# A decoder layer on eight cores: the up projection by seven block products, and the down projection's stores and last block reordered

**Profiler page.** One profiled execution on the slowest core, in us unless ns is written; L12 is line 12 of the kernel. 1 busy time (PEld: TensorE's weight loads), 2 busy tenths in 40 slices (PEclk: granted clock), 3 DMA queues, 4 the chain that ended last, 5 costly groups with the idle time before them and its releaser, 6 DMA issues.

```text
span 3439.2 us, 51443 instructions; the slowest of 8 cores (3421.2 to 3439.2 us)
## 1 busy us (share of the span) xinstructions
PE 3274.3 (95%) x19364; PEld 1634.8 (48%) x19364; DVE 1502.3 (44%) x2532; ACT 923.8 (27%) x2145; POOL 185.3 (5%) x315
## 2 busy tenths in 40 slices
PE   5998999999999989999999999999999997999995
PEld 2554454454454444445555555555444443444442
DVE  3525677677676745542222222222044444234445
ACT  2314555555555533321111111111200001100001
POOL 1000000010010011110000000000000000000000
PEclk9999999999999999999999999999999998999998
DMA  9339537857582164595766663371242335433244
GB/s 204 124 64 139 76 55 95 101 70 91 77 100 36 47 207 161 170 145 92 112 107 108 109 103 72 72 171 47 68 171 94 127 122 194 155 113 110 84 138 162
DMA packets 276942, 386.30 MB, mean 112 GB/s; under 512 B 45822, under 2 KB 237822, under 8 KB 264204
## 3 DMA queue, kind: packets, MB, share of 16 engines
q0 software_dynamic: 150336, 112.66, 28.5%
q1 hardware_dynamic: 126364, 270.35, 23.7%
HBM read 409.86 MB, written 132.12 MB: 158 GB/s over the span
## 4 chain that ended last, share of the span: by engine, by line
PE 88%; DMA 4%; DVE 4%; ACT 2%; issue 1%; SPq 1%; DVEq 0%; POOL 0%; ACTq 0%; POOLq 0%
PE bank L1154 27%; PE bank L1276 26%; PE bank L669 17%; PE bank L1059 6%; PE bank L440 5%; PE bank L713 2%; ACT Sm L808 2%; DMA x1b<-x1d 2%; PE bank L745 1%; PE bank L690 1%; DVE nm L894 1%; DMA wa<-w_in 1%; DVE Sm L891 1%; DVE Pn L906 1%; DMA wd<-wdb 1%
## 5 line engine op out<-in xcount | busy, mean ns | idle before, releaser
L1276 PE MATMUL bank<-wd,un 128*128 128x512 bf16 x4352 | 942.6, 380 | 24.3 <-DMA wd<-wdb 20.7
L1154 PE MATMUL bank<-hT,wu 128*128 128x436 bf16 (+1 forms) x5120 | 944.4, 348 | 4.0 <-DVE og L1114 4.0
L669 PE MATMUL bank<-hT,ring 128*128 128x512 bf16 (+1 forms) x3840 | 750.1, 350 | 3.0 <-DVE tb L917 1.6
L1154 PEld LDWEIGHTS bank<-hT,wu 128*128 128x128 bf16 x5120 | 501.2, 98 | 446.5 <-issue 7.7
L1276 PEld LDWEIGHTS bank<-wd,un 128*128 128x128 bf16 x4352 | 426.2, 98 | 540.7 <-issue 29.6
L1323 DVE TENSOR_TENSOR facc<-bank,facc 128x512 f32<-128x512 f32 x476 | 325.1, 691 | 515.7 <-PE bank L1276 515.7
L1184 DVE TENSOR_TENSOR ut<-rt 128x436 bf16<-128x436 f32 (+1 forms) x320 | 195.8, 612 | 742.4 <-ACT rt L1167 735.2
L669 PEld LDWEIGHTS bank<-hT,ring 128*128 128x128 bf16 x3840 | 337.0, 99 | 333.2 <-issue 12.7
L1167 ACT ACTIVATE rt<-bank 128x436 f32<-128x436 f32 (+1 forms) x320 | 170.7, 534 | 771.4 <-PE bank L1154 771.4
L808 ACT ACTIVATE Sm<-Sm,nm 128x257 f32<-128x257 f32 x544 | 270.0, 498 | 311.3 <-DVE nm L894 311.3
L1302 ACT ACTIVATE djunk<-facc 128x2048 bf16<-128x2048 f32 x17 | 32.5, 1910 | 809.6 <-DVE facc L1323 809.6
(11 more groups left out here) (102 smaller groups left out, 1476.2 us busy)
## 6 DMA issues: line engine op xcount, KB each, us to landing
wd<-wdb SPq DMA_DIRECT2D x16, 4096.0 KB, 17.4
ud<-ut SPq DMA_DIRECT2D x64, 544.0 KB, 4.0
wdb<-w_down POOLq DMA_DIRECT2D x32, 1024.0 KB, 23.3
wu<-w_up POOLq DMA_DIRECT2D x32, 1024.0 KB, 18.6
un<-ud SPq DMA_DIRECT2D x32, 1024.0 KB, 6.3
ring<-w_in POOLq DMA_DIRECT2D x24, 1024.0 KB, 14.3
x1d<-xo SPq DMA_DIRECT2D x17, 1024.0 KB, 6.9
x1b<-x1d SPq DMA_DIRECT2D x17, 1024.0 KB, 7.4
```

The source lines that it names most:

```text
L669: ins = nc.tensor.matmul(out, lhsT=ring[:, slot(n), k, cl * 128:(cl + 1) * 128], rhs=hT[:, k, tok], start=(k == 0), stop=(k == 15))
L1154: ins = nc.tensor.matmul(bank[n % 6][:, 0:w], lhsT=wu[:, fp % NW, k, f * 128:(f + 1) * 128], rhs=hT[:, k, t0:t0 + w], start=(k == 0), stop ...
L1276: ins = nc.tensor.matmul(bank[m % 8][:], lhsT=un[:, i % 3, k, (b - b0) * 128:(b - b0 + 1) * 128], rhs=wd[:, n % 2, k, q * 512:(q + 1) * 51 ...
```

**Old kernel.**

| What | Value |
|---|---|
| Time, median of 3 runs | 3453.15 us (3448.64 to 3609.28) |
| Profiled execution, its own time | 3440.31 us |
| Its span, slowest core | 3439.2 us (cores 3421.2 to 3439.2) |
| Mean granted TensorE clock | 0.987 of full speed |
| TensorE (PE) busy | 3274.3 us, 95% |
| VectorE (DVE) busy | 1502.3 us, 44% |
| ScalarE (ACT) busy | 923.8 us, 27% |
| DMA, all queues | 386.30 MB, mean 112 GB/s |
| Up projection | 1489.3 us to 2436.2 us |
| Down projection's matmuls | 2436.2 us to 3401.7 us |

**Reference program.**

```python
def decoder_layer(x, attn_fn, u_hist, pos0, ...):
    h = rmsnorm(x, norm_attn_pre)
    q, k, v, u, ga, gp = split_proj(h, w_in)
    a, k_state, v_state = attn_fn(q, k, v)
    p, u_state = pool_branch(u_hist, u, pos0, w_pool, pool_scale)
    mixed = jax.nn.sigmoid(ga) * a + jax.nn.sigmoid(gp) * p
    x = x + rmsnorm(jnp.einsum('btd,de->bte', mixed, w_out), norm_attn_post)
    h2 = rmsnorm(x, norm_mlp_pre)
    f = jnp.einsum('btf,fd->btd', jnp.square(jax.nn.relu(jnp.einsum('btd,df->btf', h2, w_up))), w_down)
    x = x + rmsnorm(f, norm_mlp_post)
    return x, k_state, v_state, u_state
# D_MODEL = 2048, D_FF = 8192
```

**Change tried.** The pieces of `w_up` are cut to four buffers and the token tiles to 364, 362 and 362 tokens of each token half. The first two pieces are computed as before, with these tiles, and beside them VectorE makes sums of the token halves (T1, T2, T4, and T3 in place in `hT`). From the third piece on, the two halves of the output features, of the input features and of the tokens form 2 by 2 blocks, and four output blocks come from seven block products of 8 matmuls each. VectorE makes four weight sums a piece; ScalarE copies partial sums out of a bank while TensorE goes on adding to the same bank; VectorE adds the parts and applies relu and square. The first slice of `wd` is loaded in four parts into the room of the `w_up` buffers. In the down projection a block is finished one block after its sum instead of two, the last block of a tile behind the first block of the next step; the store of such a block is issued one step later. The very last block is finished in pieces and stored in two halves.

```diff
-UP_TILES = [(0, 436), (436, 436), (872, 436), (1308, 436), (1744, 432)]
+HALF = NTOK // 2
+UP_TILES = [(0, 364), (364, 362), (726, 362)]
+PLAIN = 2
 NW = 5
+NU = 4
...
+    hs = U("hs", [128, 3, 8, HALF], BF16)
+    ws0 = U("ws0", [128, 4, 8, 128], BF16)
+    ev = U("ev", [128, 2, 3, 364], F32)
...
+    Z = Place(nc, ring_at, end)
+    wd0 = Z("wd0", [128, 8, D], BF16)
+    wd1 = Z("wd1", [128, 8, D], BF16)
     gmlp = Z("gmlp", [128, D], F32)
-    Z.at = ring_at + 2 * 8192
-    un = Z("un", [128, 3, 8, 512], BF16)
     x1b = Z("x1b", [128, 2, D], F32)
...
+    assert Z.at <= un0_at
+    Z.at = un0_at
+    un0 = Z("un0", [128, 8, 512], BF16)
+    fg = nc.alloc_sbuf_tensor_at("fg", [128, D], F32, offset=un0_at)
+    wd, un = (wd0, wd1), (un0, un1, un2)
...
                     ins.then_inc(*M.up("up_full", n))
                     n += 1
             M.alias("wu_free", fp, "up_full")
+        pe.wait_ge(*M.at("relu", n - 1))
+        def third(i):
+            fp, t = UNITS[i]
+            t0, w = UP_TILES[t]
+            pe.wait_ge(*M.at("result", ("c22", i)))
+            pe.wait_ge(*M.at("wsum", (fp, 4)))
+            for k in range(8):
+                ins = nc.tensor.matmul(bank[4 + i % 2][:, 0:w], lhsT=sw(fp, 4, k), rhs=hT[:, 8 + k, HALF + t0:HALF + t0 + w], start=False, stop=(k == 7), skip_group_check=True)
+            ins.then_inc(*M.up("part", ("p3", i)))
+        for i, (fp, t) in enumerate(UNITS):
+            t0, w = UP_TILES[t]
+            pb, pc, pa = bank[i % 2][:, 0:w], bank[2 + i % 2][:, 0:w], bank[4 + i % 2][:, 0:w]
+            pe.wait_ge(*M.at(f"wu{fp % NU}", fp))
+            if i >= 2:
+                pe.wait_ge(*M.at("r21", i - 2))
+            for k in range(8):
+                ins = nc.tensor.matmul(pb, lhsT=a11(fp, k), rhs=hT[:, k, t0:t0 + w], start=(k == 0), stop=(k == 7))
+            ins.then_inc(*M.up("part", ("p1", i)))
+            if i >= 2:
+                pe.wait_ge(*M.at("result", ("c11", i - 2)))
+            for k in range(8):
+                ins = nc.tensor.matmul(pc, lhsT=a12(fp, k), rhs=hT[:, 8 + k, t0:t0 + w], start=(k == 0), stop=(k == 7))
+            ins.then_inc(*M.up("part", ("p2", i)))
+            pe.wait_ge(*M.at("wsum", (fp, 2)))
+            pe.wait_ge(*M.at("tsum", ("T2", t)))
+            pe.wait_ge(*M.at("copy", (1, i)))
+            for k in range(8):
+                ins = nc.tensor.matmul(pb, lhsT=sw(fp, 2, k), rhs=hs[:, 1, k, t0:t0 + w], start=False, stop=(k == 7), skip_group_check=True)
+            ins.then_inc(*M.up("part", ("p6", i)))
+            if i > 0:
+                third(i - 1)
+            pe.wait_ge(*M.at("wsum", (fp, 3)))
+            pe.wait_ge(*M.at("tsum", ("T3", t)))
+            pe.wait_ge(*M.at("copy", (2, i)))
+            for k in range(8):
+                ins = nc.tensor.matmul(pb, lhsT=sw(fp, 3, k), rhs=hT[:, k, HALF + t0:HALF + t0 + w], start=False, stop=(k == 7), skip_group_check=True)
+            ins.then_inc(*M.up("part", ("p7", i)))
+            pe.wait_ge(*M.at("tsum", ("T1", t)))
+            if i >= 2:
+                pe.wait_ge(*M.at("result", ("c12", i - 2)))
+            for k in range(8):
+                ins = nc.tensor.matmul(pa, lhsT=sw(fp, 1, k), rhs=hs[:, 0, k, t0:t0 + w], start=(k == 0), stop=(k == 7))
+            ins.then_inc(*M.up("part", ("p5", i)))
+            pe.wait_ge(*M.at("tsum", ("T4", t)))
+            pe.wait_ge(*M.at("copy", (3, i)))
+            for k in range(8):
+                ins = nc.tensor.matmul(pb, lhsT=a22(fp, k), rhs=hs[:, 2, k, t0:t0 + w], start=False, stop=(k == 7), skip_group_check=True)
+            ins.then_inc(*M.up("part", ("p4", i)))
+            if t == 2:
+                M.alias("wu_free", fp, "part")
+        third(LAST)
...
+        for i, (fp, t) in enumerate(UNITS):
+            t0, w = UP_TILES[t]
+            pb = bank[i % 2][:, 0:w]
+            for part, (full, used) in enumerate((("p1", "u11"), ("p6", "u12"), ("p7", "u22"))):
+                act.wait_ge(*M.at("part", (full, i)))
+                if i >= 2:
+                    act.wait_ge(*M.at("result", (used, i - 2)))
+                nc.scalar.activation(out=ev[:, i % 2, part, 0:w], in_=pb, func=AF.Copy).then_inc(*M.up("copy", (part + 1, i)))
+            act.wait_ge(*M.at("part", ("p4", i)))
+            if i >= 2:
+                act.wait_ge(*M.at("result", ("u21", i - 2)))
+            nc.scalar.activation(out=r21[:, i % 2, 0:w], in_=pb, func=AF.Relu).then_inc(*M.up("r21", i))
...
+        def token_sum(which, t):
+            t0, w = UP_TILES[t]
+            k1, k2 = slice(0, 8), slice(8, 16)
+            own, far = slice(t0, t0 + w), slice(HALF + t0, HALF + t0 + w)
+            if which == "T1":
+                nc.vector.tensor_tensor(out=hs[:, 0, :, own], in0=hT[:, k1, far], in1=hT[:, k1, own], op=ALU.subtract).then_inc(*M.up("tsum", ("T1", t)))
+            elif which == "T2":
+                dve.wait_ge(*M.at("tsum", ("T1", t)))
+                nc.vector.tensor_tensor(out=hs[:, 1, :, own], in0=hT[:, k2, far], in1=hs[:, 0, :, own], op=ALU.subtract).then_inc(*M.up("tsum", ("T2", t)))
+            elif which == "T4":
+                dve.wait_ge(*M.at("tsum", ("T2", t)))
+                nc.vector.tensor_tensor(out=hs[:, 2, :, own], in0=hT[:, k2, own], in1=hs[:, 1, :, own], op=ALU.subtract).then_inc(*M.up("tsum", ("T4", t)))
+            else:
+                dve.wait_ge(*M.at("tsum", ("T1", t)))
+                nc.vector.tensor_tensor(out=hT[:, k1, far], in0=hT[:, k2, far], in1=hT[:, k1, far], op=ALU.subtract).then_inc(*M.up("tsum", ("T3", t)))
...
+        def weight_sum(fp, i):
+            slot = ws[fp % 2]
+            lo, hi = slice(0, 128), slice(128, 256)
+            A = lambda k0, cols: wu[:, fp % NU, k0:k0 + 8, cols]
+            if i == 1:
+                dve.wait_ge(*M.at(f"wu{fp % NU}", fp))
+                nc.vector.tensor_tensor(out=slot[:, 0], in0=A(0, hi), in1=A(8, hi), op=ALU.add).then_inc(*M.up("wsum", (fp, 1)))
+            elif i == 2:
+                dve.wait_ge(*M.at("wsum", (fp, 1)))
+                nc.vector.tensor_tensor(out=slot[:, 1], in0=slot[:, 0], in1=A(0, lo), op=ALU.subtract).then_inc(*M.up("wsum", (fp, 2)))
+            elif i == 3:
+                nc.vector.tensor_tensor(out=slot[:, 2], in0=A(0, lo), in1=A(0, hi), op=ALU.subtract).then_inc(*M.up("wsum", (fp, 3)))
+            else:
+                dve.wait_ge(*M.at("wsum", (fp, 2)))
+                nc.vector.tensor_tensor(out=slot[:, 3], in0=A(8, lo), in1=slot[:, 1], op=ALU.subtract).then_inc(*M.up("wsum", (fp, 4)))
...
+                    if n == 8:
+                        dve.wait_ge(*M.at("x1st0", NB - 1))
+                        dve.wait_ge(*M.at("x1st1", NB - 2))
+                        dve.wait_ge(*M.at("s1", NB - 1))
+                    if 8 <= n < 17:
+                        token_sum(("T1", "T2", "T4")[(n - 8) // 3], (n - 8) % 3)
+                    elif n == 17:
+                        weight_sum(PLAIN, 1)
+                        weight_sum(PLAIN, 2)
+                    elif 18 <= n < 21:
+                        token_sum("T3", n - 18)
+                    elif n == 21:
+                        weight_sum(PLAIN, 3)
+                        weight_sum(PLAIN, 4)
...
+        def twelve(i):
+            fp, t = UNITS[i]
+            w = UP_TILES[t][1]
+            part = ev[:, i % 2, 1, 0:w]
+            dve.wait_ge(*M.at("part", ("p3", i)))
+            nc.vector.tensor_tensor(out=part, in0=bank[4 + i % 2][:, 0:w], in1=part, op=ALU.add).then_inc(*M.up("result", ("c12", i)))
+            dve.wait_ge(*M.at("result", ("c12", i)))
+            nc.vector.scalar_tensor_tensor(out=row(fp, 0, 1, t), in0=part, scalar=0.0, in1=part, op0=ALU.max, op1=ALU.mult).then_inc(*M.up("result", ("u12", i)))
+            if t == 2:
+                M.alias("u_done", 2 * fp, "result")
+        for i, (fp, t) in enumerate(UNITS):
+            w = UP_TILES[t][1]
+            if t == 0:
+                own_free(fp, 0)
+                own_free(fp, 1)
+            part = ev[:, i % 2, 0, 0:w]
+            dve.wait_ge(*M.at("part", ("p2", i)))
+            dve.wait_ge(*M.at("copy", (1, i)))
+            nc.vector.tensor_tensor(out=part, in0=bank[2 + i % 2][:, 0:w], in1=part, op=ALU.add).then_inc(*M.up("result", ("c11", i)))
+            dve.wait_ge(*M.at("result", ("c11", i)))
+            nc.vector.scalar_tensor_tensor(out=row(fp, 0, 0, t), in0=part, scalar=0.0, in1=part, op0=ALU.max, op1=ALU.mult).then_inc(*M.up("result", ("u11", i)))
+            if i > 0:
+                twelve(i - 1)
+            part = ev[:, i % 2, 2, 0:w]
+            dve.wait_ge(*M.at("part", ("p5", i)))
+            dve.wait_ge(*M.at("copy", (3, i)))
+            nc.vector.tensor_tensor(out=part, in0=bank[4 + i % 2][:, 0:w], in1=part, op=ALU.add).then_inc(*M.up("result", ("c22", i)))
+            dve.wait_ge(*M.at("result", ("c22", i)))
```

(162 more changed lines are left out.)

22 lines of the change are left out of this document (13 added, 9 removed).

**Effect.** The kernel now needs 1.7% less time.

| What | Before | After |
|---|---|---|
| Time, median of 4 runs | 3453.52 us | 3400.56 us |
| Ratio, 95% interval | 1 | 0.9833 (0.9809 to 0.9856) |
| Profiled execution, its own time | 3440.31 us | 3382.76 us |
| Span of the slowest core | 3439.2 us | 3381.4 us |
| Mean granted TensorE clock, that core | 0.987 | 0.975 |

What follows compares the result with a forecast made beforehand. The prediction took TensorE to bound the kernel where the change acts; its terms, -109 + 5 + 7 - 21 + 40 - 12 = -90 us from about 3448, gave 3358 us, range 3318 to 3398.

Steps and rivals of the forecast that it cites:

- TensorE streams 154 ns a matmul, 109 us less: Up projection: matmuls of 362.7 tokens take 154 ns each instead of 184 ns, 835 us in all, 109 us less.
- Inside the units of seven products nothing waits: Up projection: VectorE's 3.1 us and about 1.5 us and ScalarE's 1.8 us fit in a unit of 8.6 us.
- one way to no gain: Up units: a bank's copy misses its 1.23 us product; three 0.35 us waits per unit return 95 us, time about 3450 us.
- Twelve token sums of 3 to 4 us cost 5 us of stall: First two, plain up pieces: twelve VectorE sums of 2912 elements, 3 to 4 us each, stall 5 us.
- The handover from the up to the down projection costs 7 us: Handover: the last two parts of the first down weights are issued only behind the final stores, costing 7 us.
- The late weight load's 20.7 us go: Down phase: the weight load that held TensorE 20.7 us starts about 24 us earlier, so its wait goes.
- new waits of 40 us come: Down phase: late residuals keep banks full, about 20 us once, plus four or five waits of 2 to 6 us, 20 us.
- the tail is 12 us shorter: Kernel end: the chain of residual fetch and add, about 10 us a block, starts a block earlier, 12 us less.
- Sum: -90 us: Whole kernel: -109 + 5 + 7 - 21 + 40 - 12 = -90 us, from about 3448 us.
- the chance of 0.84: Whole kernel: chance 0.84 that it gets faster, beside 0.13 for within 2% and 0.03 for slower.

**Why the prediction was right in its direction and 40 us short.**

**The main cause.** The gain is the matmuls that seven products save; that it came out at 58 us in the profiled execution, and not at the 90 us forecast, is a lower granted clock that took 32 us. With everything else of the change in place and the up projection left plain, the kernel took 3465.4 us, 0.7% more than before; with the seven products in the same schedule (sums of zeros, no record of the clock at 0.812) 3363.8 us, 2.4% less than before. The products alone are worth 102 us. With real sums the same kernel stood at 0.9773 of before in a later session, and with real sums and the old finish at 0.9744. The trace says the same: the up stage took 946.2 us before, 949.4 us plain in the new tiles, 840.4 us with the products, 109 us less than plain.

**TensorE streams 154 ns a matmul, 109 us less.** Right. At the full clock eight matmuls follow each other in 1.23 us, 153 ns each.

**Inside the units of seven products nothing waits.** Right: 0.7 us of waits in 90 units. VectorE's six operations took 0.53 to 0.54 us each (3.2 us a unit, 3.1 forecast), the copies 0.47 us (1.9, 1.8 forecast). The prediction named one way to no gain, that ScalarE's copy of a bank does not fit behind the one product between two uses of it; with a copy of 0.47 us behind a product of 1.23 us it did not open.

**Twelve token sums of 3 to 4 us cost 5 us of stall.** Wrong in size: they took 1.66 us each, the weight sums 0.69 us, and the one wait of the first unit was 0.9 us, for ScalarE's relu. The price of 3 to 4 us is that of operations on f32; both operands and the result here are bf16, and 2896 elements in 1.66 us are 0.57 ns each, half of the 1.12 ns of the f32 addition (2292 ns for 2048). The Trainium skill, VectorE: DVE Perf Modes (What auto-detection actually checks), says that a two-source operation on 16-bit tensors with unit steps can do two elements a cycle; the two rows agree.

**The handover from the up to the down projection costs 7 us.** Too small: two waits for the last parts of the first down weights, 10.7 us together, and 1.3 us for VectorE's last result, 12 us.

**The late weight load's 20.7 us go; new waits of 40 us come, as VectorE now stands on a residual that is fetched behind a weight load; the tail is 12 us shorter.** Right, nearly to the number: seven waits for VectorE's adds of 38.3 us in all, one of 20.5 us where the prediction had 20, and a tail 15.3 us shorter. What it missed is the clock beside a wait. The records at half clock in the down matmuls sum to 44 to 51 us a core after, 17 to 24 us before. Most of that falls into the waits, where it costs nothing; beside them it is 20.0 us after and 5.3 us before (median of the cores), and half of the 14.7 us between, 7 us, is lost. With the named waits, 46.2 us after and 20.8 us before, that makes 33 us, as much as the down matmuls took longer (33.3 us). Down matmuls and tail together cost 18.0 us more than before (33.3 - 15.3); the prediction's terms, with the handover, are -21 + 40 - 12 + 7 = 14 us.

**Sum: -90 us.** The changed schedule is 2.4% below before without a record at 0.812 (sums of zeros) and 2.3% with 61 us or less of it (the changed kernel in a later session), 83 and 78 us, so the sum was 7 to 12 us too large. In the traces of the same schedule with sums of zeros and of the kernel before (medians of the cores) the up stage is 105.8 us shorter where -109 + 5 = -104 was forecast, the down matmuls and the tail cost 20 us where 14 was forecast, and the up projection starts 5.3 us later (1491.5 against 1486.2 us), for which the prediction had no term. In those traces TensorE's first up matmul waits 5.9 us for the first piece of `w_up`, against 0.5 us before the change. Why that piece comes later stays open.

**The term that was missing: the granted clock.** The prediction took the clock of the trace before, 1.00 in the up projection, for given and had no term for it. In the measurement the slowest core stood at 0.812 for 169 us, worth 32 us, and nearly half of it (76 us) in the output projection, whose code the change does not touch. The first 1500 us became 17.1 us longer over the cores, and 15.2 us on that core, of which 76 us x 0.188 = 14 us are this. 90 forecast less 32 is 58, and the profiled span fell by 57.8 us; that it fits so closely is luck, since on that core the up stage saved 3 us more than forecast and the down phase with the tail cost 3 us more. The other two executions that the ratio counts took 3400.25 and 3400.86 us; their slowest cores have a mean clock of 0.971 against 0.975, by an estimate 14 us more (0.004 x 3400), which is nearly the whole difference to 3382.76 us. Leaving the clock out made the chance of 0.84 for a gain over 2% too high: 1.7% was measured in that session, 2.3% (1.8 to 2.8%) with the same kernel in a later one.

**Whose is the lower clock?** Shown: it is not fixed to the seven products, since two kernels with them had no record of it in one session, and it comes to the output projection, whose code is the same in all. Shown too: it differs between runs of one kernel and between cores of one run, while the two cores of a pair (0 and 1, 2 and 3, and so on) have equal totals in each trace. Not shown: whether the change makes it likelier. No trace of the kernel before has it, but one of its executions without a trace had a core at a mean clock of 0.976 and took 3471.07 us, and one of the kernel with the plain up projection had a core at 0.973 and took 3501.82 us. The Trainium skill, TensorE: Matmul & The Clock Gate, Part 1 (Seeing it yourself), describes a peak-current limiter that takes a die to 13/16 of the clock under dense matmuls of several cores, depending on the data. The level agrees (0.812). That it holds the whole die while the load lasts does not agree with these traces: it came in pieces of 4 to 15 us, in one trace to two cores of a die and not to the other two, and most of the dense time of eight cores ran at 1.00. Executions without a trace come nearer to it: all four cores of one die had a mean clock of 0.832 to 0.833 in 3858.91 us of the changed kernel, and 0.833 to 0.837 in 3961.52 us of the kernel before. That it depends on the data no run here could show: sums of zeros had none, nor had real sums beside them.

**The new finish is a trade and no gain.** With the seven products and the finish as before, the kernel stood at 0.9744 and 0.9756 of before, in two sessions; with the new finish at 0.976 (zero sums) and 0.9773. The intervals overlap, but from the first down matmul to the end it took 1013 to 1014 us with the finish as before and 1017 to 1018 us with the new one (medians of the cores), 4 us more, where the prediction's terms make -21 + 40 - 12 = 7 us. The trace explains it: the new finish takes away a weight wait of 17 to 25 us and 14 us of tail, and puts some 35 us of waits for adds, and 10 us more of matmuls at half clock, in their place.

**What to carry to other kernels.**

Saving matmuls pays in full where the work around them fits behind the stream: 11.7% fewer columns made the stage 11% shorter (840.4 against 946.2 us), because VectorE has 4.1 us of work in a unit of 8.6 us and ScalarE 1.9 us, and no copy is longer than one product. Before moving a step earlier in an engine's program, ask which transfer it waits for and what stands behind it in the same program: here an addition moved ahead of the adds that free the banks, its residual was fetched behind a 4 MB load, and 20 us of TensorE hung on it. A wait on TensorE costs more than its length where the clock is at half beside it: price both. Read the granted clock stage by stage before explaining a stage by its code; a stage whose code the change does not touch is the control.

**What the runs showed of the hardware.**

- A third level of TensorE's granted clock, 0.812, beside 1.00 and 0.5: pieces of 4 to 15 us, in the output projection in 3 of the 8 traces, and in one of them on four cores in the up projection too.
- A matmul of 362 columns costs 153 ns from start to start at 1.00 and 186 ns at 0.812 (362 columns at 2.4 GHz are 151 ns; 186 x 0.812 = 151 ns).
- Adding into a bank (start off) that ScalarE has just copied costs TensorE nothing: 0.7 us of waits in 270 such copies.
- A 1 MB fetch issued 3 us behind a 4 MB load on the same queue (with a 1 MB load and a 1 MB store there too) landed after 21.5 us; at the kernel's end the same fetch took 6.9 and 7.3 us.
- Clock at half beside waits: with 46 us of waits in the down matmuls TensorE worked 20 us at half clock, with 21 us of waits 5 us.
